# Splitting the first weight piece of a wide expert job inside the narrow job ahead of it

### What is the reference?

```python
def moe_swiglu(x, router_w, router_b, wg, wu, wd):
    ...
    logits = xt.astype(F32) @ router_w.astype(F32) + router_b.astype(F32)
    top_logit, top_idx = lax.top_k(logits, TOP_K)
    top_w = jax.nn.softmax(top_logit, axis=-1)
    ...
    def expert_block(args):
        tok, w, e = args
        xb = xt[tok]
        h = jax.nn.silu(xb @ wg[e]) * (xb @ wu[e])
        return (h @ wd[e]).astype(F32) * w[:, None]
    ...
    out = jnp.zeros((n_tok, D), F32).at[row_tok].add(y.reshape(n_rows, D))
```

### What was edited?

In a narrow job that has a wide one behind it, ScalarE and VectorE now split both halves of the wide job's piece 0 at step 30, ahead of the last silu and of its product, which come at step 31. The split of piece 1 stays behind the narrow job. TensorE's and SyncE's programs are the same as before.

```diff
+EARLY_AT = STEP[("B", NCH - 1)]
...
 (ScalarE, narrow_job)
+                    if i == EARLY_AT and next_wide:
+                        for h in range(2):
+                            expert_split(J + 1, n + 1, 0, h)
                     if i in H_AT:
                         silu(H_AT[i])
...
                 if next_wide:
-                    for i in range(2):
-                        for h in range(2):
-                            expert_split(J + 1, n + 1, i, h)
+                    for h in range(2):
+                        expert_split(J + 1, n + 1, 1, h)
...
 (VectorE, narrow_job)
+                    if i == EARLY_AT and next_wide:
+                        for h in range(2):
+                            expert_split(n + 1, 0, h)
                     if i in H_AT:
                         make_h(H_AT[i])
...
                 if next_wide:
-                    for i in range(2):
-                        for h in range(2):
-                            expert_split(n + 1, i, h)
+                    for h in range(2):
+                        expert_split(n + 1, 1, h)
```

### What does the profiler show before the change?

One profiled execution on the slowest core, in us unless ns is written; L12 is line 12 of the kernel. 1 busy time (PEld: TensorE's weight loads), 2 busy tenths in 40 slices (PEclk: granted clock), 3 DMA queues, 4 the chain that ended last, 5 costly groups with the idle time before them and its releaser, 6 DMA issues.

```text
span 1082.5 us, 15639 instructions
## 1 busy us (share of the span) xinstructions
PE 1049.4 (97%) x6164; PEld 805.5 (74%) x6164; DVE 662.6 (61%) x912; ACT 535.1 (49%) x814; POOL 90.1 (8%) x101
## 2 busy tenths in 40 slices
PE   8998999999899999999999999999999999999995
PEld 7976888888799788886657886557887557887562
DVE  6878645545668789982039884119975109986104
ACT  5674534444357657771047772128764108765102
POOL 0002000000100039930000000000000000000002
PEclk9998999999999999999999999999999999999997
DMA  9933655454262419998999999999999999999991
GB/s 381 405 110 140 252 180 200 184 194 176 99 232 103 159 61 381 371 377 352 421 421 421 421 421 376 423 420 420 422 420 376 422 420 421 421 420 377 420 417 46
DMA packets 48012, 343.28 MB, mean 317 GB/s; under 512 B 5360, under 2 KB 5488, under 8 KB 6592
## 3 DMA queue, kind: packets, MB, share of 16 engines
q1 hardware_dynamic: 46656, 336.09, 76.8%
q0 software_dynamic: 992, 5.56, 1.5%
q10 hardware_dynamic: 288, 0.59, 0.1%
HBM read 341.17 MB, written 1.05 MB: 316 GB/s over the span
## 4 chain that ended last, share of the span: by engine, by line
PE 86%; DVE 7%; ACT 4%; issue 1%; DMA 1%; DVEq 0%; ACTq 0%
PE bank L816 14%; PE bank L566 13%; PE bank L568 12%; PE bank L567 12%; PE bank L807 6%; PE bank L718 6%; PE bank L721 6%; PE bank L724 6%; PE bank L793 3%; DVE wlo L1599 2%; PE bank L560 1%; PE bank L739 1%; PE bank L880 1%; PE bank L798 1%; ACT whi L971 1%
## 5 line engine op out<-in xcount | busy, mean ns | idle before, releaser
L1599 DVE TENSOR_TENSOR wlo<-raw,whi 128x1024 fp32r<-128x1024 f32 x260 | 306.4, 1231 | 18.8 <-ACT whi L1152 17.7
L1152 ACT ACTIVATE whi<-raw 128x1024 fp32r<-128x1024 f32 x260 | 255.9, 1052 | 2.4 <-PE bank L568 2.4
L568 PE MATMUL bank<-whi,al 128*128 128x512 f32 (+1 forms) x624 | 234.6, 376 | 0.0
L816 PE MATMUL bank<-raw,xg 128*64 128x256 f32 x1408 | 161.6, 380 | 0.0
L1277 DVE TENSOR_TENSOR wlo<-raw,whi 128x1024 fp32r<-128x1024 f32 x110 | 130.4, 1221 | 27.2 <-ACT whi L971 26.4
L1651 DVE TENSOR_TENSOR he<-he,bank 128x128 f32<-128x128 f32 x44 | 12.7, 288 | 219.2 <-ACT he L1207 219.2
L566 PE MATMUL bank<-whi,xgh 128*128 128x512 f32 x352 | 142.5, 405 | 3.3 <-DVE wlo L1599 2.9
L567 PE MATMUL bank<-wlo,xgh 128*128 128x512 f32 x352 | 137.1, 389 | 0.0
L568 PEld LDWEIGHTS bank<-whi,al 128*128 128x128 f32 x624 | 118.2, 189 | 22.1
L816 PEld LDWEIGHTS bank<-raw,xg 128*64 128x64 f32 x1408 | 98.5, 137 | 46.0 <-issue 2.2
L971 ACT ACTIVATE whi<-raw 128x1024 fp32r<-128x1024 f32 x114 | 115.3, 1057 | 23.1 <-PE bank L568 17.4
(11 more groups left out here) (283 smaller groups left out, 1360.2 us busy)
## 6 DMA issues: line engine op xcount, KB each, us to landing
raw<-W SPq DMA_DIRECT2D x319, 1024.0 KB, 11.4
scr<-gb_d POOLq DMA_DIRECT2D x3, 1024.0 KB, 5.0
scr<-wbd_d POOLq DMA_DIRECT2D x2, 512.0 KB, 6.2
x<-gb_d POOLq DMA_DIRECT2D x1, 1024.0 KB, 9.3
out_d<-acc SPq DMA_DIRECT2D x4, 256.0 KB, 2.0
x<-x_d SPq DMA_DIRECT2D x1, 512.0 KB, 4.2
x<-x_d ACTq DMA_DIRECT2D x1, 512.0 KB, 7.8
rtab<-rt_d POOLq DMA_DIRECT2D x1, 228.0 KB, 2.8
```

The source lines that it names most:

```text
L568: return nc.tensor.matmul(out, sl, mh, start=False, stop=last, skip_group_check=True)
L816: last = nc.tensor.matmul(bank[n * NARROW:(n + 1) * NARROW, c % 2, 0:FC].rearrange("p (a n) -> p a n", a=2), xg[:, kk, :], gu[:, :, n * P: ...
L1152: nc.scalar.activation(whi[:, q % SPLIT, h * HW:(h + 1) * HW], raw[:, i % RING, h * HW:(h + 1) * HW], ACT.Copy).then_inc(hi_rdy, 1)
L1599: V.tensor_tensor(wlo[:, q % SPLIT, h * HW:(h + 1) * HW], raw[:, i % RING, h * HW:(h + 1) * HW], whi[:, q % SPLIT, h * HW:(h + 1) * HW].bi ...
```

### What were the times without the change?

| | before |
|---|---|
| median of three runs | 1084.34 us |
| profiled execution, its own time | 1084.33 us |
| profiled execution, span | 1082.5 us |
| busy PE, DVE, ACT | 97%, 61%, 49% of the span |
| mean granted TensorE clock | 0.988 of full speed |
| DMA in the expert stage | 420 to 421 GB/s in most slices |

### What did the forecast say?

TensorE, busy 97% of the span, was taken to bound the expert stage. Each wide job starts 2.1 us later, 1.7 us with the later gap gone; three times, 5 to 6 us lost: 1089.6 us, range 1086.8 to 1093 us.

### What happened to the run time?

Change in run time: +0.87%.

The change makes the kernel slower. It takes 1094.7 us (median of five runs, 1092.56 to 1095.03) against 1083.83 us before (median of five runs, two more than ahead of the prediction). Over all these runs the ratio is put at 1.0087 with a 95% interval of 1.0073 to 1.0102; the two medians alone give 1.0100. The profiled execution has a span of 1092.6 us, 10.1 us more than before, at a mean granted clock of 0.984 of full speed (0.988 before).

A forecast was written before the change was run, and what follows sets the result against it.

The forecast's parts named there:

- the idle time of ScalarE ahead of that silu: Ahead of the narrow job's last silu: ScalarE's idle 3.17 us can't be used, since the load lands only at 724.6 us.
- the two high and two low parts: Between load and product: high parts end near 726.6, low parts about 728.0 us; the product moves 3.2 us later.
- the wait of 0.98 us at each wide start: Where a wide job begins, TensorE's wait for the first low part goes; three times, about 3 us to win.
- some 0.4 us more: Three pieces into the wide job: a gap of some half a microsecond goes, raising the possible win to 4 us.
- TensorE stands about 3 us at each change: In the middle of D9: TensorE waits about 3 us for the product before turning the last hidden chunk.
- run after the stand as fast as before the change: Half of D9 and D10 after TensorE's stand: only the stand delays them, D10 ending near 731.3 instead of 728.18 us.
- The way to the other side: At piece 0's load: some 3 us earlier, the split fits ScalarE's idle time, giving 1081 us; faster by over 0.3%: 6%.

### Why the prediction had the direction right and the size wrong

The main cause of the loss is the order of work on ScalarE and VectorE. The early split stood ahead of the narrow job's last silu and product, and it had to wait for the wide job's first weight piece, which lands only when that silu is due. ScalarE stood 11.5 us for these loads at the three narrow-to-wide changes, and TensorE 10.69 us for the products behind them; after two of these three stands TensorE then ran at its lower clock, which cost 3.97 us more. All this took the kernel from 1083.83 to 1094.7 us. With the split put behind the silu and the product, and nothing else changed, it took 1083.4 us, where the kernel before took 1084.64 us on the same chip. With the split left ahead of them but fed from a ring slot that had landed already (a wrong piece, so that only the wait was left out), it took 1082.29 us on that chip.

Point by point:

- That the idle time of ScalarE ahead of that silu can't be used, because the load of the piece lands just then: right. ScalarE waited 2.91, 4.35 and 4.28 us for it.
- That the two high and two low parts then stand between the load and the product: right. At the second change they took from 726.95 to 730.39 us, 3.44 us; the forecast had 3.4 us, from 724.6 to about 728.0 us.
- That the wait of 0.98 us at each wide start goes: right, all three are gone. That some 0.4 us more come back at each change: right for the first two, where 0.41 and 0.36 us came back between the wide start and the end of the next narrow job. Behind the third it was 1.0 us: that wide job started 11.13 us late, and the span ended 10.1 us late.
- That TensorE stands about 3 us at each change, ahead of the matmuls that turn (transpose) the narrow job's last hidden chunk: mis-sized. It stood 2.63, 4.07 and 3.99 us, 10.69 instead of 9 us. The load's landing was read from one execution of the kernel before and taken as fixed against TensorE's place. After the first narrow-to-wide change TensorE ran 1.26 us later, yet the piece for the second one landed 2.3 us later than before (726.92 against 724.6 us).
- That D9 and D10, the narrow job's last two weight pieces, run after the stand as fast as before the change: this is the step that failed, a term left out of the sum. The forecast moved their end by the stand alone and kept 2.75 us for their 12 matmuls. They took 3.96 us at the second and 5.08 us at the third change, where the granted clock had fallen to its lower level (0.79 and 0.64 on average over the stretch); together with the turns that is 3.97 us. With TensorE kept busy by 12 unused matmuls in each stand, the granted clock stayed at 1.00 and the kernel took 1090.68 us, against 1095.08 us for the change on the same chip. So without the fall of the clock the time would have come out near the forecast.

The forecast of 1089.6 us is 5.8 us above the measured time before, and the loss was 10.9 us. The difference is 5.1 us. The lower clock (3.97 us) and the longer stands (1.7 us) add up to 5.7 us, of which 0.6 us came back behind the third change, beyond the forecast's 0.4 us. The way to the other side, a load some 3 us earlier, was not what happened. The run fed from a landed slot shows about what it would have been worth: 2.35 us were gained there (1082.29 against 1084.64 us), where the forecast's 1081 us meant 3.3 us.

### What carries over to other kernels?

Before an instruction is moved ahead of others on an engine that works in order, look up when its own input lands, not only whether the engine is idle there: an idle engine ahead of a late load only moves the wait onto whatever stands behind. When the wait ends on TensorE, price the stand and then the matmuls behind it at either level of the granted clock. If the piece can't be made to land earlier, the split belongs behind the work that the other engine waits for; here that merely gave back the time before the change, because ScalarE's next instruction, the copy of the turned chunk, then waited in its place.

### What did the runs show of the hardware?

The clock's fall differed from stand to stand: it stayed at 1.00 through the stretch after a stand of 2.63 us at the first change, and fell after 4.07 us at the second and 3.99 us at the third, where 12 matmuls took 3.96 and 5.08 us. In the repetition on another chip the stands were 2.84, 3.22 and 3.56 us; the 12 matmuls took 2.74, 3.98 and 5.33 us. So the third change lost more than the second although it stood no longer in the first of these profiles; what sets that was not settled.

The time at which a load lands wobbles between executions by a microsecond or more against TensorE's place. In the four profiled executions with the split ahead of the silu and waiting for its load (two of the change, two with the unused matmuls) ScalarE waited between 2.91 and 4.35 us for it, and at the first change alone, which nothing that the change does precedes, 2.91, 3.12, 3.12 and 4.28 us. In the busy stretch the loads land one by one about 2.5 us apart, and a delay early in a narrow job was still there at its end. SyncE issued the first loads inside the second narrow job from 663.6 us on before the change and from 664.8 us on after it. The first four landed at 668.5, 671.4, 674.7 and 677.1 us before, and at 669.7, 673.4, 677.2 and 679.7 us after; the last of these is 2.6 us late, and the wide job's first piece at the end of that narrow job was 2.3 us late. Why the first of these loads land 2.4 to 3.8 us apart was not tried.
